# Identity products in TensorE's wait at a joint, and the last products of a joint ordered by half of the columns

### What is the reference?

```python
def first_block(x, mem, ...):
    h = token_mixer(rmsnorm(x, norm_mix_pre), w_in, ..., w_mix_out)
    x = x + rmsnorm(h, norm_mix_post)                                  # joint 1
    h = memory_cross_attention(rmsnorm(x, norm_cross_pre), rmsnorm(mem, mem_norm), w_cq, w_ck, w_cv, w_co)
    x = x + rmsnorm(h, norm_cross_post)                                # joint 2
    h = conv_glu_ffn(rmsnorm(x, norm_ffn_pre), w_ffn_in, ..., w_ffn_out)
    x = x + rmsnorm(h, norm_ffn_post)                                  # joint 3
    return x

def rmsnorm(x, gain):
    return x * rsqrt(mean(x * x, axis=-1) + 1e-6) * gain
```

### What was edited?

Three things change at each joint, and nothing between the joints. (1) In `tile_T(k, 1)`, after the bank is free and before the wait for `x_half`, TensorE multiplies the 128x128 identity by itself 11 times, in plain float32, into the bank that the transposes then overwrite. (2) In the last group of `proj_acc`, tile 1 takes the four pieces for the left half of the columns first, and then the four pieces for the right half; the hook with `tile_T(k, 0)` stays ahead of the last piece, now ahead of its right half, and `piece_free` is given in the second round. (3) ScalarE squares the left half of tile 1 before it rounds the two pieces, and the right half after them; VectorE makes its first remainder between the two halves of tile 1 and no longer between the tiles.

```diff
--- before.py
+++ after.py
@@ -727,6 +727,10 @@
 
                 for h in range(2):
                     b = bank(("xn", k, t, h))
+                    if t and h == 0:
+
+                        for _ in range(11):
+                            mm(b[:, 0:P], ident, ident, start=True, stop=True)
                     pe.wait_ge(S("x_half"), 4 * (k - 2) + 2 * t + h + 1)
                     for i in range(4):
                         c = 4 * h + i
@@ -837,13 +841,13 @@
                 pieces = [(key, k) for key in keys for k in range(2)]
                 last = len(pieces) - 1
 
-                def products(c, q, r, t, free):
-
-                    for n in range(2):
+                def products(c, q, r, t, free, sides=(0, 1)):
+
+                    for n in sides:
                         tok = slice(t * P, (t + 1) * P)
                         ins = mm3(acc[:, t, n, :], (src[0][:, c, tok], src[1][:, c, tok]),
                                   part(r, lambda z: z[:, n * 512:(n + 1) * 512]), c == 0, c == last,
-                                  q if free and n == 0 else 0)
+                                  q if free and n == sides[0] else 0)
                         if c == last:
                             ins.then_inc(S("acc_ready"), 1)
 
@@ -852,16 +856,19 @@
                 for group in groups:
                     held = {}
                     for t in range(NT):
-                        for c in group:
-                            if (t, c) in hooks:
-                                hooks[t, c]()
-                            if t == 0:
-                                held[c] = piece(*pieces[c])
-                            if c == 0 and use > 1:
-                                pe.wait_ge(S("acc_free"), NT * (use - 2) + t + 1)
-                            if need:
-                                need(t, c)
-                            products(c, *held[c], t, t == (c > group[0]))
+
+                        ends = t == NT - 1 and group[-1] == last
+                        for sides in ((0,), (1,)) if ends else ((0, 1),):
+                            for c in group:
+                                if (t, c) in hooks and sides != (0,):
+                                    hooks[t, c]()
+                                if t == 0:
+                                    held[c] = piece(*pieces[c])
+                                if c == 0 and use > 1 and sides != (1,):
+                                    pe.wait_ge(S("acc_free"), NT * (use - 2) + t + 1)
+                                if need and sides != (1,):
+                                    need(t, c)
+                                products(c, *held[c], t, t == (c > group[0]) and sides != (0,), sides)
 
             def wide(out, key, k, done=None, free=None, tiles=range(NT)):
 
@@ -1469,12 +1476,14 @@
                 act.wait_ge(S("x_half"), 4 * (k - 2) + 2 * t + 2)
                 root_of(x[:, t, :], t, rms_x)
 
+            def acc_square(use, t, n):
+
+                act.wait_ge(S("acc_ready"), 4 * (use - 1) + 2 * t + n + 1)
+                i = 2 * t + n
+                link(A(squared[:, 0:512], acc[:, t, n, :], ACT.Square, accum_out=sbank[:, i:i + 1]), "acc_squared")
+
             def acc_root(use, t):
 
-                for n in range(2):
-                    act.wait_ge(S("acc_ready"), 4 * (use - 1) + 2 * t + n + 1)
-                    i = 2 * t + n
-                    link(A(squared[:, 0:512], acc[:, t, n, :], ACT.Square, accum_out=sbank[:, i:i + 1]), "acc_squared")
                 act.wait_ge(S("half_mean"), NT * (use - 1) + t + 1)
                 link(A(rms[:, t:t + 1], sbank[:, 2 * t + 1:2 * t + 2], ACT.Sqrt, scale=1.0 / DM, bias=half_mean[:, t:t + 1]),
                      "rms")
@@ -1486,8 +1495,12 @@
 
             def joint_roots(use, key):
 
+                acc_square(use, 0, 0)
+                acc_square(use, 0, 1)
                 acc_root(use, 0)
+                acc_square(use, 1, 0)
                 feed(key)
+                acc_square(use, 1, 1)
                 acc_root(use, 1)
 
             def tile_XH(k, g, X):
@@ -2046,6 +2059,8 @@
                     dve.wait_ge(S("acc_squared"), at + 1)
                     link(tt(tmp[:, 0:512], acc[:, t, 0, :], gain[:, 0:512], ALU.mult))
                     link(ts(half_mean[:, t:t + 1], sbank[:, 2 * t:2 * t + 1], 1.0 / DM, EPS, ALU.mult, ALU.add), "half_mean")
+                    if t:
+                        remainder(2 * SLOT_AT[key] + 2, (2 * SLOT_AT[key] + 2) % NR)
                     dve.wait_ge(S("acc_squared"), at + 2)
                     link(tt(tmp[:, 512:DM], acc[:, t, 1, :], gain[:, 512:DM], ALU.mult), "acc_free")
                     inverse(t, rms)
@@ -2053,7 +2068,7 @@
                         half = slice(h * 512, (h + 1) * 512)
                         link(stt(out=x[:, t, half], in0=tmp[:, half], scalar=rstd[:, t:t + 1], in1=x[:, t, half],
                                  op0=ALU.mult, op1=ALU.add), "x_half")
-                    remainder(2 * SLOT_AT[key] + 2 + t, (2 * SLOT_AT[key] + 2 + t) % NR)
+                remainder(2 * SLOT_AT[key] + 3, (2 * SLOT_AT[key] + 3) % NR)
 
             def scaled_scores(u):
```

### What does the profiler show before the change?

The page is one execution under the profiler, slowest core; times in us unless marked ns, Lnnn a source line. Parts: engine busy times, 40 slices in busy tenths (PEclk is TensorE's granted clock), DMA queues, the critical chain, the costliest instruction groups (busy, mean ns, idle before and its releaser), DMA issues.

```text
span 656.0 us, 10871 instructions; the slowest of 8 cores (649.4 to 656.0 us)
## 1 busy us (share of the span) xinstructions
PE 577.0 (88%) x4206; PEld 473.9 (72%) x4206; DVE 424.8 (65%) x795; ACT 322.6 (49%) x584; POOL 39.4 (6%) x53
## 2 busy tenths in 40 slices
PE   3999999999987889999999999899799781967774
PEld 2999999998876689999999888688687440222221
DVE  3888677896576589988888744585633259543342
ACT  5876431775586567656556633465244421211112
POOL 1000000000000000000000000000000004333220
PEclk9999999999989989999999999989799975555555
DMA  8956647244543177988765597459569957999995
GB/s 247 293 167 201 222 149 208 66 129 130 191 129 128 42 202 236 304 285 280 278 200 176 186 306 244 156 176 281 187 193 295 330 178 220 333 346 330 343 329 157
DMA packets 36559, 145.26 MB, mean 221 GB/s; under 512 B 4120, under 2 KB 5528, under 8 KB 32284
## 3 DMA queue, kind: packets, MB, share of 16 engines
q1 hardware_dynamic: 29072, 105.40, 50.6%
q0 software_dynamic: 4752, 33.56, 15.4%
q10 hardware_dynamic: 2684, 5.61, 2.9%
HBM read 144.41 MB, written 1.19 MB: 222 GB/s over the span
## 4 chain that ended last, share of the span: by engine, by line
PE 74%; DMA 11%; DVE 8%; ACT 3%; issue 3%; DVEq 0%; ACTq 0%; POOLq 0%
PE ring L698 13%; PE ring L701 12%; PE ring L702 12%; DMA sb_experts<-experts,sb_area 10%; PE acc L698 6%; PE acc L702 5%; PE acc L701 5%; PE acc L893 4%; PE ring L1080 2%; PE ring L1446 1%; PE acc L1426 1%; PE ring L1019 1%; PE ring L733 1%; PE acc L746 1%; DMA sb_area<-x 1%
## 5 line engine op out<-in xcount | busy, mean ns | idle before, releaser
L1511 ACT ACTIVATE sb_halves<-sb_raw 128x1024 fp32r<-128x1024 f32 x132 | 137.1, 1058 | 106.4 <-PE ring L698 59.6
L2033 DVE TENSOR_TENSOR sb_halves<-sb_raw,sb_halves 128x1024 fp32r<-128x1024 f32 x132 | 157.4, 1223 | 44.4 <-ACT sb_halves L1511 42.5
L698 PE MATMUL ring<-sb_XH,sb_halves 128*128 128x256 f32 x544 | 155.4, 286 | 0.3 <-DVE sb_halves L2033 0.2
L701 PE MATMUL ring<-sb_XL,sb_halves 128*128 128x256 f32 x544 | 153.9, 283 | 0.0
L702 PE MATMUL ring<-sb_XH,sb_halves 128*128 128x256 f32 x544 | 153.9, 283 | 0.0
L698 PEld LDWEIGHTS ring<-sb_XH,sb_halves 128*128 128x128 f32 x544 | 104.3, 192 | 3.2 <-issue 2.9
L701 PEld LDWEIGHTS ring<-sb_XL,sb_halves 128*128 128x128 f32 x544 | 104.3, 192 | 0.0
L702 PEld LDWEIGHTS ring<-sb_XH,sb_halves 128*128 128x128 f32 x544 | 104.3, 192 | 0.0
L1426 PE MATMUL acc<-sb_xrows,sb_row_hot 64*128 64x512 f32 x64 | 38.6, 705 | 36.9 <-DVE sb_area L2631 33.2
L2631 DVE SCALAR_TENSOR_TENSOR sb_area<-sb_experts,acc 128x1024 f32<-128x1024 f32 x28 | 34.1, 1221 | 45.8 <-DMA sb_experts<-experts,sb_area 42.9
L1426 PEld LDWEIGHTS acc<-sb_xrows,sb_row_hot 64*128 64x128 f32 x64 | 16.1, 309 | 63.2 <-DVE sb_area L2631 43.0
(11 more groups left out here) (421 smaller groups left out, 985.0 us busy)
## 6 DMA issues: line engine op xcount, KB each, us to landing
sb_raw<-wstream SPq DMA_DIRECT2D x132, 512.0 KB, 5.2
sb_area<-wstream SPq DMA_DIRECT2D x46, 512.0 KB, 6.8
sb_whole<-wstream SPq DMA_DIRECT2D x14, 512.0 KB, 7.6
sb_area<-gains ACTq DMA_DIRECT2D x3, 512.0 KB, 6.8
sb_area<-mem SPq DMA_DIRECT2D x1, 1024.0 KB, 16.0
sb_area<-consts SPq DMA_DIRECT2D x1, 1024.0 KB, 9.7
relvec<-relrow ACTq DMA_DIRECT2D x1, 1024.0 KB
sb_keys<-keys ACTq DMA_DIRECT2D x1, 1024.0 KB, 11.7
```

Source lines behind the costliest of these rows:

```text
L698: ins = mm(out, w[0], x[0], start=first, stop=False)
L701: mm(out, w[0], x[1], start=False, stop=False)
L1511: A(hi[:, r, :], raw[:, r, :], ACT.Copy).then_inc(S("hi_ready"), 1)
L2033: tt(lo[:, r, :], raw[:, r, :], hi[:, r, :].bitcast(F32), ALU.subtract).then_inc(S("lo_ready"), 1)
```

### How fast was the old version?

| | |
|---|---|
| runs (device time, slowest core) | 657.53, 657.88 and 686.79 us, median 657.88 us |
| the profiled execution's own time | 657.81 us |
| its span on the slowest core (core 0) | 656.0 us, so 1.81 us lie around the span |
| spans of the eight cores | 656.0 (core 0), 654.4, 654.5, 652.4, 652.2, 649.4, 652.0, 653.6 us (core 7) |
| busy on core 0: TensorE, VectorE, ScalarE, GpSimd | 577.0, 424.8, 322.6, 39.4 us |
| joint 1, 2, 3 on core 0 | near 183, 229 and 424 us |

### What was expected?

TensorE's idle waits and the slow stretches behind them were taken to bound the slowest core. Core 1's 654.4 us less 0.05, 0.69 and 0.32 gave 653.3, plus 1.81 around the span 655.1 us; range 652.8 to 657.6.

### What happened to the run time?

Change in run time: -0.46%.

The changed kernel takes 653.19 us (median of 20 runs, 652.43 to 661.2), the kernel before 656.83 us (median of 20 runs, 655.27 to 701.46). Their ratio is 0.9954, with a 95% interval from 0.9938 to 0.9969: 2.0 to 4.1 us less, and as forecast less than 2%. Three executions of the kernel before took far longer (670.61, 686.79 and 701.46 us), and the ratio leaves such slow runs out. The profiled execution took 652.67 us, 5.1 less than that of before.

What follows compares the result with a forecast made beforehand.

Steps and rivals of the forecast that it cites:

- The identity products fit in the wait: At each joint, 22 records take 2.45 us inside TensorE's 2.80 us wait, about 0.2 us to spare, at no cost.
- A filled wait keeps the clock: At the joints, leaving 0.2 us idle instead of 2.80 keeps TensorE's clock up; assumed, worth 0 to 1.98 us on core 0.
- The first rival: The clock falls behind the joints anyway, so core 0 keeps its 1.98 us: 656.8 us, chance 0.17.
- The remark that the fall began right after the eight transposes: At the joints, this fits the rule that transposes do not count as busy for the clock, without proving it.
- The joint times: First transpose of tile 1 to end of second pass: 8.2, 8.2 and 8.4 us at core 0's three joints.
- The order by halves: At the tail of each joint 0.23 us less, 0.69 in all, plus a 0.32 us transpose stall gone at joint 2.
- The roundings and the remainder hidden: At joint 1, moved roundings end half a microsecond before the right half's square, the remainder one microsecond before L2050.
- The sum: Core 0 falls to 653.0 us, core 1 to 653.3 and becomes the bound; with 1.81 us around it, 655.1 us.
- late fall: A clock fall from 523 to 530 us, on core 1 but not core 2, costing 2.0 us; the sum left it unchanged.
- third rival: Cores 0 and 1 are spared the fall at 523 us, 2.0 us less each: 653.8 us, chance 0.15.
- The term of 1.98 us: Gain from keeping the clock up at the three joints: 0.48, 0.29 and 1.21 us on core 0, 0.05 on core 1.
- The rival "slower": Identity products outlast the wait and delay the transposes, at half clock by 2.2 us per joint: 663.4 us, chance 0.05.

Runs made afterwards that it cites:

- e5_double: The changed kernel with 22 identity products per joint in place of 11: 655.34 and 656.0 us in two runs, 684 to 718 in four.
- e1b_identity_only: The kernel before with the 11 identity products at each joint and the old order: 668.09 us median of eight runs, ratio 0.9953 to the kernel before.
- e2c_order_only: The changed kernel without its identity products: 669.81 us median of twelve runs, ratio 0.9977 to the kernel before.
- third set: Follow-up runs on a third chip of the changed kernel, each part alone, and a version with one more filled wait; the kernel before took 671.20 us median there.
- the second: Follow-up runs on a second chip of the changed kernel, one without filler, and ones with 5 or 22 products; the kernel before took 683.1 to 688.9 us.
- e2b_order_only: The changed kernel without its identity products, on the second chip: 686.2 to 712.3 us in six runs.
- a2_after_third: The changed kernel itself, run again on the third chip: 666.79 us median of seven runs, ratio 0.9931 to the kernel before.
- e6_five: The changed kernel with 5 identity products per joint in place of 11: 664.80 us median of six runs, ratio 0.9675 to the kernel before.

### Why was the prediction right, and where it was not?

It said 655.1 us, from 652.8 to 657.6, within 2%; the measured 653.19 us lies in the range, 1.9 us below the value. Of these, 1.0 us is the starting point: the sum began at the profiled 657.81 us, and the median of 20 runs is 656.83. The gain was forecast as 2.7 us and measured as 3.6. By its steps:

- **The identity products fit in the wait.** Right in place, a little short in size: 2.62 us against 2.45. The rate was right: 44 records take 5.07 us and 22 take 2.62, 0.111 us for each further one. What was left out is the end of the last record, 0.17 us more than one step, which the chain's row does not hold. The spare 0.2 us were used up and the products still ended 0.03 us before the transposes. e5_double shows that an overrun is cheaper than the prediction had it, as VectorE hides half.
- **A filled wait keeps the clock.** The assumption it rested on holds in every profile with the 11 products: 1.00 at all joints of the first measurement, and no fall to 0.50 at a joint in any other. e1b_identity_only and e2c_order_only show that it is the products, not the order, that do it. The first rival (the clock falls anyway) is out. The remark that the fall began right after the eight transposes fits joint 1 of core 0 alone: at its joints 2 and 3 the transposes themselves ran slow, 1.87 and 1.94 us.
- **The joint times.** Forecast 8.2, 8.2 and 8.4 us; measured 8.27, 8.27 and 8.48. The 0.09 us more than the joints without a fall (8.18 and 8.39) cost nothing: the transposes start 0.09 us sooner behind a filled wait, but their second half waits for `x_half` as it did (0.22 us idle and no longer 0.16), so the end stays where it was.
- **The order by halves.** Right: 0.23 us from the last product to the addition, and the stall at joint 2 gone. Forecast 1.01 us in all; 1.3 and 1.4 us in the third set (its interval alone is 0.7 to 2.4 us).
- **The roundings and the remainder hidden.** Right, with 0.62 us of ScalarE and 0.96 us of VectorE to spare.
- **The sum.** Here a step missed. It left the late fall at 523 us in place (third rival, chance 0.15, 653.8 us, which is nearer to the result); that fall was spared on cores 0 and 1 in the profiled execution, and 2.0 us of core 0's 5.1 are that. From joint to joint the sum is good: 1.03 us forecast and measured between joints 1 and 2, 0.52 and 0.50 between 2 and 3. That it also agrees with the 3.1 us that remain of core 0's 5.1 is luck, as the 0.65 us lost ahead of joint 1 and the 0.8 us gained in the expert stage nearly cancel. Core 1 was to be the bound with 653.3 us and ended at 646.6: of its 7.8 us, 2.7 came ahead of joint 1, 2.0 are the late fall, about 1 is the forecast, and about 2 stay unexplained. The number for the slowest core is right in part by that luck.
- **The late fall.** The other traces show more of it. The wait of 6.50 us stands on two of the eight cores before and nowhere else: it is 4.49 us on every core of the nine profiled kernels whose three waits were filled, but 4.49 or, where the clock stood at 0.81, 5.19 us also in the three profiles of the order alone. So it can't be said that the products spared it. No experiment addressed that fall alone, and why it did not come stays open.
- **The price of a fall.** The term of 1.98 us for core 0 and 0.05 for core 1 was read from one execution on one chip. In the third set the products were worth 3.0 to 3.1 us, and in the second 34 us stood between the kernel with them and the one without. The profile of before held a hint of it. The earlier trace rows show 0.66 for core 1, which the prediction took for a short fall; read microsecond by microsecond, cores 0 and 1 stood at 0.81 from 523 us, at 0.50 from 525 to 528 us, and at 0.81 again up to 542 us. Core 1 of the kernel before, the next stretch:

```profile
530.00:540.00 10.00, 8.12 (x100) 4.26 (x100) 7.09 (x31) 2.88 (x7) 0.00 (x0) 0.81 0.40 139
```

It stood at 0.81 on core 0 too, a level that is neither of the two the prediction reckoned with. Here it came to one pair of cores, 97 us behind the start of joint 3's transposes on core 0, so not every 0.81 follows the idle wait of a joint.

- **The rival "slower".** It needed products that outlast the wait or a clock that is low when they start. Neither occurred in the first measurement; a doubled filler made it real, at 4 us.

What stays open: why chips differ so much in the second part of a fall, why five products were enough at joints 1 and 2 and not at joint 3, what ties the cores together at 0.81, and why some runs of the filled kernels still took 666 us and more.

### What carries over to other kernels?

A wait of TensorE of 2.6 to 3.8 us in the middle of dense work was worth filling here with matmuls that nothing reads, cut to end just before the awaited data: that cost nothing, and it spared the slow stretch behind the wait. Twice as many cost 3.5 to 4.1 us. Price such a fall on more than one chip, and follow the granted clock for a hundred microseconds behind it, not only over the next few instructions. To see what an edit of this kind does, run each part alone beside the kernel before in the same set; the parts added up here, while a comparison across chips would have been off by 15 us.

### What did the runs show of the hardware?

- The granted clock has a level of 0.81 between the two others. It came to several cores together, also to cores without a short fall of their own, and lasted 160 to 212 us behind joint 1 of e2b_order_only, whose wait was idle for 2.58 us.
- On two chips out of the three, 50 runs of kernels whose joints wait idle were all above 681 us; of 32 runs with all three waits filled, 17 were below 657 us. With half of the filler, none of six was.
- 24 transposes held the clock at 1.00 through the three waits of one execution, as 22 records of plain products did.
- The first transposes behind an idle wait start 0.09 us later than behind a filled one (from the start of the last product 2.97 us in e2c_order_only, 2.88 in a2_after_third). With five products and then 1.38 us idle it was 2.88 us as well (e6_five).
